# Block choice of the attention heads as 0/1 rows multiplied into the exponentials, with new steps for the next head's projections

**Profile.** One profiled execution on the slowest core, in us unless ns is written; L12 is line 12 of the kernel. 1 busy time (PEld: TensorE's weight loads), 2 busy tenths in 40 slices (PEclk: granted clock), 3 DMA queues, 4 the chain that ended last, 5 costly groups with the idle time before them and its releaser, 6 DMA issues.

```text
span 2744.5 us, 49671 instructions; the slowest of 8 cores (2731.4 to 2744.5 us)
## 1 busy us (share of the span) xinstructions
PE 2474.4 (90%) x14824; PEld 1275.8 (46%) x14824; DVE 1491.7 (54%) x2744; ACT 1525.6 (56%) x2966; POOL 1059.4 (39%) x1458
## 2 busy tenths in 40 slices
PE   2598878899989999999986998979998999999999
PEld 2344433455555544444543444435554554444444
DVE  1488864444433374756636887634444336564754
ACT  4476554787883362544526665568888435442532
POOL 5456655321115533344434554611111454333333
PEclk9799999999999999999997999989999999999999
DMA  8566655762212273544515333140000215443431
GB/s 195 84 98 115 113 95 121 198 127 41 70 59 73 69 217 95 174 146 131 154 47 88 60 56 65 44 139 17 17 9 24 93 55 168 136 144 96 141 116 54
DMA packets 101361, 270.62 MB, mean 99 GB/s; under 512 B 11584, under 2 KB 32192, under 8 KB 99888
## 3 DMA queue, kind: packets, MB, share of 16 engines
q1 hardware_dynamic: 70224, 195.55, 22.8%
q0 software_dynamic: 30880, 71.90, 17.1%
HBM read 309.28 MB, written 47.33 MB: 130 GB/s over the span
## 4 chain that ended last, share of the span: by engine, by line
PE 69%; DVE 9%; issue 7%; ACT 7%; DMA 3%; POOL 3%; POOLq 0%; DVEq 0%; ACTq 0%; SPq 0%
PE ps L114 62%; PE ps L117 4%; PE ps L121 4%; DVE accv L139 2%; DMA xt<-x 1%; DVE MT L127 1%; ACT agv L124 1%; DVE agv L139 1%; DMA wv<-w_v 1%; DMA wx<-w_xbc 1%; POOL actT L127 1%; ACT PT L124 1%; ACT junk L124 1%; POOL R L158 1%; ACT lnv L124 1%
## 5 line engine op out<-in xcount | busy, mean ns | idle before, releaser
L114 PE MATMUL ps<-hT,wup 128*128 128x512 bf16 x2816 | 616.3, 379 | 0.0
L139 DVE SCALAR_TENSOR_TENSOR agv<-ps,pfm_sb,agv 128x511 f32<-128x511 f32 x704 | 481.6, 742 | 53.7 <-ACT agv L124 39.1
L114 PEld LDWEIGHTS ps<-hT,wup 128*128 128x128 bf16 x2816 | 275.5, 98 | 327.8
L124 ACT ACTIVATE agv<-ps,pfm_sb 128x512 f32<-128x512 f32 x352 | 266.1, 777 | 261.2 <-POOL actT L127 166.0
L127 POOL TENSOR_TENSOR actT<-agv 128x512 bf16<-128x512 f32 x176 | 224.1, 1273 | 370.7 <-ACT agv L124 339.0
L124 ACT ACTIVATE PT<-ps 128x512 bf16<-128x512 f32 (+3 forms) x640 | 317.4, 531 | 67.9 <-PE ps L114 54.4
L114 PE MATMUL ps<-wdn,actT 128*128 128x512 bf16 x1408 | 309.3, 379 | 1.4 <-POOL actT L127 1.4
L127 POOL TENSOR_TENSOR x<-x,tb 128x512 f32<-128x512 f32 x128 | 162.5, 1270 | 322.1 <-DVE tb L127 322.1
L114 PE MATMUL ps<-hT,wqk 128*128 128x512 bf16 x1024 | 263.6, 384 | 15.2 <-POOLq L1917 14.1
L127 DVE TENSOR_TENSOR tb<-ps,gate_bc 128x512 f32<-128x512 f32 x128 | 88.4, 691 | 332.6 <-PE ps L114 332.6
L158 POOL TENSOR_SCALAR_AFFINE_SELECT PT<-PT 128x128 bf16<-128x128 bf16 x256 | 73.1, 295 | 499.5 <-ACT PT L124 496.1
(11 more groups left out here) (185 smaller groups left out, 3772.8 us busy)
## 6 DMA issues: line engine op xcount, KB each, us to landing
wup<-scr_wup SPq DMA_DIRECT2D x176, 512.0 KB, 4.3
wx<-w_xbc POOLq DMA_DIRECT2D x96, 256.0 KB, 4.7
x<-x SPq DMA_DIRECT2D x48, 512.0 KB, 4.3
y<-x SPq DMA_DIRECT2D x32, 512.0 KB, 5.5
scr_wup<-w_up POOLq DMA_DIRECT2D x22, 512.0 KB, 7.9
wdn<-scr_wdown SPq DMA_DIRECT2D x22, 512.0 KB, 5.5
scr_v<-vst SPq DMA_DIRECT2D x64, 132.0 KB, 2.9
vtok<-scr_v SPq DMA_DIRECT2D x8, 1056.0 KB, 15.1
```

The source lines that it names most:

```text
L114: return NO_INST if self.h is None else self.h.matmul(out, lhsT=lhsT, rhs=rhs, start=start, stop=stop)
L124: return NO_INST if self.h is None else self.h.activation(out=out, in_=in_, func=func, **kw)
L139: return NO_INST if self.h is None else self.h.scalar_tensor_tensor(out=out, in0=in0, scalar=scalar, in1=in1, op0=op0, op1=op1)
```

**Timings so far.**

| | before |
|---|---|
| time, median of 3 runs | 2744.94 us (2744.0 to 2745.86) |
| profiled execution, its own time | 2746.08 us |
| its span, slowest core (8 cores: 2731.4 to 2744.5) | 2744.5 us |
| TensorE busy | 2474.4 us, 90% |
| ScalarE busy | 1525.6 us, 56% |
| VectorE busy | 1491.7 us, 54% |
| GpSimd busy | 1059.4 us, 39% |
| HBM traffic | read 309.28 MB, written 47.33 MB |
| score and mask matmuls, first and last start | scores 491.3 to 2140.5 us, masks 501.9 to 2139.7 us |

**Task.**

```python
q = rms_norm(q.reshape(bsz, seq, ATTN_HEADS, ATTN_HEAD_DIM), q_norm_g).transpose(0, 2, 1, 3)
k = rms_norm(k.reshape(bsz, seq, ATTN_HEADS, ATTN_HEAD_DIM), k_norm_g).transpose(0, 2, 1, 3)
...
k_mean = jnp.mean(kb.astype(jnp.float32), axis=3)
gate = jnp.einsum("bhsd,bhnd->bhsn", q.astype(jnp.float32), k_mean)
fully_past = jnp.arange(nb)[None, :] < q_blk[:, None]
gate = jnp.where(fully_past, gate, -jnp.inf)
_, sel = lax.top_k(gate, n_sel)
...
p = jax.nn.softmax(logits, axis=-1).astype(v.dtype)
```

**Change tried.** The choice is kept as 0/1 rows with 1 for chosen (is_ge in place of is_lt). SyncE stores them to HBM and loads each pair of rows back spread over 128 partitions (tile mk). VectorE multiplies them into PT, in a unit of its own two steps behind the score (MLAG). The value matmuls come five steps behind in place of three (LAG). The mask matmuls and their constant eblk are gone. The former unit "qn" is parted into "ql" (Ln), "qn" (Exp) and "qd" (the product on VectorE), with a table of steps for each, and rs has three buffers. To make room, the conversion of the output weights is interleaved with the heads on SyncE with one buffer wof, and wout is loaded in three parts, the last after the last masked step; the output matmuls take the parts in that order. The stores of y wait on 8 semaphores in place of 16.

```diff
-LAG = 3
+LAG = 5
+MLAG = 2
+QA = [(0, 0), (2, 6), (8, 10), (15, 16), (20, 21), (25, 26), (28, 29), (32, 35)]
+QL = [3, 8, 13, 19, 24, 28, 31, 37]
+QN = [4, 10, 15, 20, 25, 29, 32, 38]
+QD = [6, 13, 15, 22, 25, 29, 38, 42]
+G2, G3 = 42, 44
 def side_units(h):
     at = {}
     for m in range(8):
-        at.setdefault(5 * m + 1, []).append(("qa", h, m, 0))
-        at.setdefault(5 * m + 3, []).append(("qa", h, m, 1))
-        at.setdefault(5 * m + 6, []).append(("qn", h, m))
-    at.setdefault(45, []).append(("g2", h))
-    at.setdefault(48, []).append(("g3", h))
+        at.setdefault(QD[m], []).append(("qd", h, m))
+        at.setdefault(QN[m], []).append(("qn", h, m))
+        at.setdefault(QL[m], []).append(("ql", h, m))
+        for part in range(2):
+            at.setdefault(QA[m][part], []).append(("qa", h, m, part))
+    at.setdefault(G2, []).append(("g2", h))
+    at.setdefault(G3, []).append(("g3", h))
     return at
+def masked(j, kt):
+    return j >= 2 and kt // 2 <= 2 * j
+def row_of(j, kt):
+    return (0 if j == 2 else 5) + kt // 2
...
+        if MLAG <= n < len(steps) + MLAG and masked(*steps[n - MLAG][1:]):
+            yield ("k",) + steps[n - MLAG]
...
# TensorE, "s"
-                masked = j >= 2 and blk <= own
-                i = e.mm(u.t[:, c0:512], kT[hb][:, kt * 128:(kt + 1) * 128], qT[hb][:, j * 512 + c0:(j + 1) * 512],
-                         True, not masked)
-                if masked:
-                    m0 = 256 if blk == own else 0
-                    e.wait_ge(*PS.of("gate3", b, h, 1).out)
-                    i = e.mm(u.t[:, m0:512], eblk[:, blk, :], nm2[hb][:, (j - 2) * 512 + m0:(j - 1) * 512], False, True)
-                i.then_inc(*u.filled)
+                e.mm(u.t[:, c0:512], kT[hb][:, kt * 128:(kt + 1) * 128], qT[hb][:, j * 512 + c0:(j + 1) * 512],
+                     True, True).then_inc(*u.filled)
# TensorE, "p"
+                if masked(j, kt):
+                    e.wait_ge(*pt_msk.at(b, h, j, kt))
# TensorE, output matmuls
-                e.wait_ge(*d_wout[0].at(b))
-                e.wait_ge(*d_wout[1].at(b))
-                for k in range(16):
-                    i = e.mm(u.t[:], yT[tt % 3][:, k, :], wout[k // 8][:, k % 8, nch * 512:(nch + 1) * 512], k == 0, k == 15)
+                for n in range(16):
+                    k = (n + 8) % 16 if n < 8 else (n - 4) if n < 12 else n - 12
+                    if n % 4 == 0 and n != 4:
+                        e.wait_ge(*d_wout[(1, 1, 0, 2)[n // 4]].at(b))
+                    i = e.mm(u.t[:], yT[tt % 3][:, k, :], wout[k // 8][:, k % 8, nch * 512:(nch + 1) * 512], n == 0, n == 15)
# ScalarE
-                e.act(lnv[m % 2][:], u.t[:], AF.Ln, bias=epsT[:, 0:1]).then_inc(*u.drained)
-                e.wait_ge(*u.out)
-                p = h * 8 + m - 2
-                if p >= 0:
-                    e.wait_ge(*PS.of("qk1", b, p // 8, p % 8).out)
-                e.act(rs[m % 2][:], lnv[m % 2][:], AF.Exp, scale=-0.5).then_inc(*q_rs.tick(b, h, m))
+                p = h * 8 + m
+                if p >= 3:
+                    e.wait_ge(*PS.of("qk1", b, (p - 3) // 8, (p - 3) % 8).out)
+                e.act(rs[p % 3][:], u.t[:], AF.Ln, bias=epsT[:, 0:1]).then_inc(*u.drained)
+            elif kind == "qn":
+                m = s[2]
+                e.wait_ge(*PS.of("qk2", b, h, m).out)
+                r3 = rs[(h * 8 + m) % 3]
+                e.act(r3[:], r3[:], AF.Exp, scale=-0.5).then_inc(*q_rs.tick(b, h, m))
# VectorE
+            elif kind == "k":
+                j, kt = s[2:]
+                p = PT[steps.index((h, j, kt)) % NPT]
+                q = row_of(j, kt)
+                m0 = 256 if kt // 2 == 2 * j else 0
+                e.wait_ge(*PS.of("s1", b, h, j, kt).out)
+                e.wait_ge(*d_mk[(h * 6 + q // 2) % 4].at(b, h, q // 2))
+                e.tt(p[:, m0:512], p[:, m0:512], mk[(h * 6 + q // 2) % 4][:, q % 2, m0:512], ALU.mult).then_inc(
+                    *pt_msk.tick(b, h, j, kt))
# SyncE
+        def mask_rows(h, i):
+            n = h * 6 + i
+            if n >= 4:
+                o = (n - 4) % 6
+                j, blk = (2, 2 * o + 1) if o < 2 else (3, 0) if o == 2 else (3, 2 * o - 4)
+                e.wait_ge(*pt_msk.at(b, (n - 4) // 6, j, 2 * blk + 1))
+            e.dma(mk[n % 4][:], scr_m[h % 2, 2 * i:2 * i + 2, :].partition_broadcast(128)).then_inc(*d_mk[n % 4].tick(b, h, i))
...
+            if kind == "g3":
+                e.wait_ge(*PS.of("gate3", b, h, 0).out)
...
+                e.dma(scr_m[h % 2, 0:5, :], nm2[h % 2][0:5, 0:512]).then_inc(*d_sm[0].tick(b, h, 0))
+                e.wait_ge(*PS.of("gate3", b, h, 1).out)
+                e.dma(scr_m[h % 2, 5:12, :], nm2[h % 2][0:7, 512:1024]).then_inc(*d_sm[0].tick(b, h, 1))
+                e.wait_ge(*d_sm[0].at(b, h, 1))
+                for i in range(4):
+                    mask_rows(h, i)
+            elif kind == "k" and s[2] == 2 and s[3] in (3, 7):
+                mask_rows(h, 4 + s[3] // 4)
...
+            elif kind == "k" and s[1:] == (7, 3, 13):
+                e.wait_ge(*pt_msk.at(b, 7, 3, 13))
+                e.dma(wout[0][:, 0:4, :], scr_w[0:4].rearrange("k p c -> p k c")).then_inc(*d_wout[2].tick(b))
```

More of the change, by code:

```diff
@@ L282, in attn_order @@
             yield ("qa", 0, m + 2, 1)
+        yield ("ql", 0, m)
         yield ("qn", 0, m)
+        yield ("qd", 0, m)
     yield ("g2", 0)
@@ L286, in attn_order @@
     steps = [(h, j, kt) for h in range(8) for (j, kt) in chunks(b)]
[L287 to L291, removed]
+    for n in range(len(steps) + LAG):
+        if n < len(steps):
+            h, j, kt = steps[n]
+            yield ("s", h, j, kt)
+            k = n % 40
+            for u in (side_units(h).get(k + 40, []) if h else []) + (side_units(h + 1).get(k, []) if h < 7 else []):
+                yield u
+        if MLAG <= n < len(steps) + MLAG and masked(*steps[n - MLAG][1:]):
+            yield ("k",) + steps[n - MLAG]
         if n >= LAG:
             yield ("p",) + steps[n - LAG]
[L294 to L304, removed]
+        if n < len(steps):
+            if k == 1:
+                yield ("wq", h + 2)
+            if b == 0 and h < 2 and k % 5 == 3:
+                yield ("ws", h * 8 + k // 5)
+            if b == 0 and 1 <= h <= 4 and k in (12, 32):
+                yield ("am", 2 * h - 2 + k // 20)
+            if h == 7:
+                for u in LAST_HEAD.get(k, []):
+                    yield u
 def pair(p):
@@ L462, in build @@
     scr_v = nc.dram_tensor("scr_v", [16, 128, 2, 4, 132], BF16).ap()
+    scr_m = nc.dram_tensor("scr_mask", [2, 12, 512], BF16).ap()
     scr_g = nc.dram_tensor("scr_gate", [2, NSEQ, 1024], F32).ap()
@@ L504, in build @@
     mean_b = sb("mean_b", [128, 128], BF16)
-    eblk = sb("eblk", [128, 8, 128], BF16)
     tri_f = sb("tri_f", [128, 128])
@@ L538, in build @@
     wa = r.ring("wa", 2, [128, 8, 1024], BF16)
-    big_ones = r.one("big_ones", [128, 1024], BF16)
     junk_a = r.one("junk", [128, 1024], BF16)
     r = Room(YR)
-    wf = r.ring("wof", 2, [128, 1024])
+    mk = r.ring("mk", 4, [128, 2, 512], BF16)
+    wf = r.one("wof", [128, 1024])
     wb = r.ring("wob", 2, [128, 1024], BF16)
-    grow = r.one("grow", [2, 512])
-    brow = r.one("brow", [2, 512])
     wap = [place(YR + 98 * KB + 512 + 8 * KB * i, "wap", [128, 8, 512], BF16) for i in range(2)]
@@ L599, in build @@
     sq = r.ring("sq", 2, [128, 512], BF16)
-    lnv = r.ring("lnv", 2, [128, 512])
-    rs = r.ring("rs", 2, [128, 512])
+    rs = r.ring("rs", 3, [128, 512])
+    brow = r.one("brow", [2, 512])
     qT = r.ring("qT", 2, [128, S], BF16)
@@ L604, in build @@
     r = Room(r.off + KB)
+    grow = place(r.off, "grow", [2, 512])
     junk_b = r.one("junk", [128, 1024], BF16)
@@ L645, in build @@
     phase = nc.alloc_semaphore("phase_done")
-    d_const, d_wa, d_wof, d_wob, d_gate = slots("d_const", 3), slots("d_wa", 2), slots("d_wof", 2), slots("d_wob", 2), slots("d_gate", 1)
+    d_const, d_wa, d_wof, d_wob, d_gate = slots("d_const", 3), slots("d_wa", 2), slots("d_wof", 1), slots("d_wob", 2), slots("d_gate", 1)
     d_wap, d_brow = slots("d_wap", 2), slots("d_brow", 1)
     consts, act_prep, dve_prep, wo_scaled = sig("consts"), sig("act_prep"), sig("dve_prep"), sig("wo_scaled")
-    d_xt, d_x1, d_y = slots("d_xt", 8), slots("d_x1", 4), slots("d_y", 16)
+    d_xt, d_x1, d_y = slots("d_xt", 8), slots("d_x1", 4), slots("d_y", 8)
     squared, rooted, xnormed, xn_used = sig("squared"), sig("rooted"), sig("xnormed"), sig("xn_used")
-    zeroed = sig("zeroed")
     d_wq, d_wv = slots("d_wq", 2), slots("d_wv", 1)
@@ L664, in build @@
         "y_off", "y_sum", "yg_set", "y_ssq", "y_eps", "y_rstd", "ys_set"))
-    d_wout, d_gbc = slots("d_wout", 2), slots("d_gbc", 2)
+    d_sm, d_mk, pt_msk = slots("d_sm", 1), slots("d_mk", 4), sig("pt_msk")
+    d_wout, d_gbc = slots("d_wout", 3), slots("d_gbc", 2)
```

(72 more changed lines are left out.)

**Estimate beforehand.** It took TensorE to set the attention stage's pace, ScalarE next, at 36 us a head: 59 us saved in the heads less 4 us for late output weights, 55 us saved, giving 2690 us, 8 in 10 between 2664 and 2732.

**Outcome.** The edit hardly moved the run time (-0.29%).

| | before | after |
|---|---|---|
| time, median of all 13 runs | 2745.86 us | 2739.71 us |
| ratio after to before | | 0.9971, 95% interval 0.9962 to 0.9981 |
| profiled execution, its own time | 2746.08 us | 2735.46 us |
| its span, slowest core | 2744.5 us | 2733.6 us |
| TensorE busy | 2474.4 us | 2434.1 us |

What follows compares the result with a forecast made beforehand.

Steps and rivals of the forecast that it cites:

- The sum: Whole kernel: 59 us saved in the attention heads, less 4 us lost on late output weights, 55 us saved.
- What bounds the stage: Attention stage: TensorE sets the pace, ScalarE is next; a head falls from about 40 to 36 us.
- The parted logarithm and exponential: Attention stage, ScalarE: 7.8 us of idle time before the inverse root, in 280 us, goes with the new order.
- the 22 full mask matmuls per head: Attention heads, TensorE: removing them frees at most 4.8 us per head, 77 us over 16 heads.
- The three steps of slack: Attention heads: VectorE's mask products have three steps of slack before the value matmuls.
- VectorE's products: Attention heads: 24 products at 0.686 us add 16 us per head, 33 in all, still under 36.
- The rival: Attention heads: 0/1 rows come late by DMA, stalls of 7 us per head, 2780 us; chance of slower 0.09.
- small store: Round trip of the 0/1 rows: a small store takes 2.9 us to land, the broadcast loads follow.
- The late part of the output weights: Last quarter, loaded after the last masked step: 2 us lost per sequence, 4 in all.

**Why the prediction missed.**

It forecast 2690 us, 55 us saved, with a range from 2664 to 2732 us. Measured were 8 us (ratio 0.9971, 2739.71 us).

**The main cause.** The change makes room for its tiles by cutting the buffers of the output weights' conversion from two to one. GpSimd scales these weights in 16 rounds, only in the first two heads of the first sequence. With one buffer a round is load (5.3 us median to landing), then product (1.1 us), then hand-over, and one starts every 7.3 us in place of 4.8. GpSimd works in order, and its causal selects, which the value matmuls need, stand behind its wait for the load. Leaving the conversion out of the changed kernel shortened the first attention stage from 340.2 to 297.2 us and the kernel to 0.9813 of the one before. Cutting the buffer alone in the kernel before lengthened that stage from 326.2 to 356.8 us and the kernel by 1.04%. Without any 0/1 rows, the changed kernel's first stage was still 329.6 us, against 298.0 us with the same single buffer and the rounds spread over four heads. So the single buffer, at one round every five steps, costs about 30 us of the 43 (30.6 us in the kernel before, 31.6 us here). About 11 us more come with the rows (15 us by the middle core of eight), whose stores and loads SyncE issues in one order with the conversion's loads. The changed kernel with two buffers was not run. The Trainium skill puts the fixed part of a DMA at about 2.0 us ("DMA: Bandwidth & Descriptors", the section "Anatomy of one DMA"); its fit gives an estimate of 3.2 us for these 512 KB on GpSimd's path. The trace, on SyncE's path, has 3.5 us at the least and 5.3 us in the median.

**The step that failed.** The sum had no term for the conversion: it took 4 us off every head but the last in both sequences alike, some 29 us a stage. The second stage did save 29.2 us; the first grew by 14.0 us, and without the conversion it would have saved 29.0. The description of the change names the one buffer, and the trace of before shows GpSimd waiting 16.4 us for those loads even with two.

**What bounds the stage.** "TensorE sets the pace, ScalarE is next, a head will take 36 us": in the second sequence a head took 289.2/8 = 36.2 us, from 39.8. The size was right, 29.2 us saved in that stage where 29 to 30 were forecast, but the working was in part lucky. Taking out the mask matmuls was to free 4.8 us of TensorE per head, and 36 was chosen above 33.5 for TensorE and 34 for ScalarE because the two would hinder each other. In the second stage TensorE's busy time fell from 296.8 to 268.5 us, 3.5 us per head and not 4.8; its idle time hardly changed (21.6 to 20.7 us), and ScalarE was busy 251.7/8 = 31.5 us per head. So the gain was smaller because a mask matmul gave back less than its price, and no new hindrance by ScalarE shows. Why it gave back less is open.

**The parted logarithm and exponential.** The prediction saw 7.8 us of idle time before the exponential that makes the norm's factor rs and put it down to its own logarithm. The row names the logarithm for only 0.4 us of it, but the idle time did go with the parting: 8.5 us before, 0.7 us after, both from 1820 to 2110 us.

**What gave that gain.** The prediction put it down to the 22 full mask matmuls per head. That is not all. With the old steps of the next head's units put back (and the conversions spread over four heads), the second stage took 344.0 us, longer than the 318.4 us with mask matmuls; with the new steps it took 288.2 us. Taking the matmuls away paid only together with the new steps. By the traces the link is VectorE's wait for rs, 86.2 us with the old steps and 34.6 us with the new ones in 240 us: the products that the value matmuls need stand behind it. The kernel before waited 123.2 us there at little cost, as nothing of that kind stood behind. The three steps of slack that the prediction trusted were not enough by themselves. What the new steps would bring with the mask matmuls in place wasn't run, so the shares of the two can't be told apart.

**VectorE's products.** Priced at 0.686 us by a reduction; they take 0.419 us. By the Trainium skill ("VectorE: DVE Perf Modes", the perf-mode tier table) a bf16 tensor_tensor in SBUF runs at 2x; with the 151 cycles that the section on the TRN2 errata adds for an fp32 tensor_tensor, that makes an estimate of (256+151)/0.96 = 424 ns, and the trace agrees with a median of 418 ns.

**The rival.** It was late rows, 7 us of stall per head. In the second sequence rows and products together cost 2.5 us in all (3.4 us with the conversions as changed). The price of a "small store", 2.9 us, was that of a 132 KB one; the rows' store of 5 and 7 KB took 4.3 us in the changed kernel's chain of waits. The mechanism exists, though. With the conversions spread over heads 0 to 3 the first stage took 328.6 us, against 298.0 without rows. There the rows of two heads were made 6 us before SyncE issued their store, which stood behind a wait for a conversion in SyncE's order, and from 540 to 680 us the loads of the rows landed in a median of 7.5 us, against 5.1 us with no conversion at all.

**The late part of the output weights.** Forecast 4 us; the projections grew by 4.9 and 1.2 us, of which 4.1 us is waiting for those loads.

**What to carry to other kernels.**

Read a change for what it takes away to make room: a ring cut from two buffers to one turns its period into load plus work, and if that is longer than the steps between two uses, everything in the same engine's order waits. Where work is done once, in the first pass alone, cost the passes separately. A product moved to an in-order engine is off the path only if nothing that waits stands in front of it; the order of units, not the engine's busy share, decides. The same holds for the engine that only issues DMAs: a store that is ready waits behind a store that is not.

**What was not expected of the hardware.**

Two pieces of work that were harmless each by itself were not harmless together. With the conversions spread over heads 0 to 3 and no rows the first stage took 298.0 us, with rows and no conversions 297.2 us, with both 328.6 us. Two loads of the weights took 11.1 and 11.4 us there, and the rows that SyncE had to issue behind them were late by 6 us each time. How much of the 30 us is that order and how much the slower landing of the rows (7.5 against 5.1 us) was not separated. TensorE's granted clock went down with its busy time: 1.00 with 39.08 us busy in 40, 0.77 with 25.37 us busy. Over 460 to 600 us a projection matmul took 421 ns on average in the changed kernel and 389 ns in the one before, so part of a stall's cost is paid in slower matmuls.
